# Slot lists of experts 3 to 31 from a table in DRAM, filled by indirect scatters, in a mixture-of-experts layer

## The diff under test

For experts 3 to 31 the list products of each round are gone. VectorE makes for each token and each of its 4 choices a pair (token, gate) and its row in a DRAM table `slot_table` of 80 x 32 rows of 8 bytes, in three steps inside expert 0's round (`chosen_pairs`). GpSimd zeroes the table and then issues 16 indirect scatters of 128 pairs each, then expert 2's gather, waits for the scatters, and loads the table into `slot`. VectorE makes all indices at once (`index_slots`) and copies one column in each round. Expert 2 keeps its list by products. Expert 1's tokens alone are listed by four products ahead of expert 0's first unit, so its gather is issued earlier; expert 0's list moves behind its unit 7. The stores of `h1_rows` move from SyncE's queue to ScalarE's. At the start the halo rows are loaded before the first rows of x, the second scaling of the pooling weights stands before the first halo addition, and the counts of the warming products change (20 to 24 at the start, 3 to 8 smaller ones before expert 0's rows are picked, 8 to none before expert 1).

```diff
@@ -39,6 +39,7 @@
 ABSENT = 4096
+LISTED = 3
 MORE = -(-SEQ // S) - 1
@@ -54,12 +55,11 @@
 DEPTH = 3
-WARM = 20
+WARM = 24
 WARM_ROUTE = 5
...
 WARM_CHOSEN = 6
-WARM_PLACE = 3
-WARM_SECOND = 8
+WARM_PLACE = 8
 FILLED = 2
@@ -148,6 +148,7 @@
         acc_dram = nc.dram_tensor("acc_rows", [SEQ + P, D], F32, kind="Internal").ap()
+        slot_dram = nc.dram_tensor("slot_table", [S * E, 2], F32, kind="Internal").ap()
         gub_dram = nc.dram_tensor("gu_bias_parts", [NB, E, 2 * F], BF16, kind="Internal").ap()
@@ -189,7 +190,11 @@
         sidx_all = sb("sidx_all", [P, E], I32)
+        gidx_all = sb("gidx_all", [P, E], I32)
         sidx = sb("sidx", [P, 1], I32)
+        pairs = sb("pairs", [P, NT, TOPK, 2])
+        place_of = sb("place_of", [P, NT, TOPK])
+        row_of = sb("row_of", [P, NT, TOPK], I32)
         gu_bias = sb("gu_bias", [P, BANK], BF16)
@@ -236,6 +241,9 @@
         slot_x = sb("slot_x", [P, 2])
+
+        chosen_at = xt[:].rearrange("p k s -> p (k s)")[:, 0:NT * TOPK * E].rearrange("p (t k e) -> p t k e", t=NT, k=TOPK)
+        there = ht[:].rearrange("p k s -> p (k s)")[:, 0:NT * TOPK * E].rearrange("p (t k e) -> p t k e", t=NT, k=TOPK)
 
...
@@ -468,6 +487,9 @@
 
+        tokens_1 = ps_gu[0:S, 3, 0:PARTS]
+        listed_0 = ps_y[0:S, 1, 0:2 * PARTS]
+
         last_sums = (ps_gu[:, 2:4], ps_t[:], ps_y[:], ps_gu[:, 0:2])
@@ -477,10 +499,10 @@
 
-            load_rows(0)
             sp.dma_start(halo[0:META, :], meta).then_inc(halo_landed, 16)
...
                 sp.dma_start(halo[t * HALO:(t + 1) * HALO, :], x[0, t * P - HALO:t * P, :]).then_inc(halo_landed, 16)
+            load_rows(0)
             for h in range(2):
@@ -519,7 +541,6 @@
                 sp.wait_ge(h1_ready, t + 1)
-                sp.dma_start(h1_dram[t * P:(t + 1) * P, :], h1[:, t, :]).then_inc(h1_stored, 16)
                 sp.dma_start(acc_dram[t * P:(t + 1) * P, :], h1[:, t, :]).then_inc(acc_stored, 16)
@@ -671,6 +692,8 @@
                 copy_turned(turned[:, t % 2], ps_gu[:, 2 * (t % 2):2 * (t % 2) + 2, :]).then_inc(h1_copied, 1)
+                act.wait_ge(h1_ready, t + 1)
+                act.dma_start(h1_dram[t * P:(t + 1) * P, :], h1[:, t, :]).then_inc(h1_stored, 16)
 
@@ -713,7 +736,7 @@
                         high_part(1, (GU, unit[1]))
-                    if first and unit == (GU, KD - 1):
+                    if second and unit == (GU, 3):
                         act.wait_ge(gates_turned, 1)
@@ -721,6 +744,7 @@
                         act.wait_ge(y_free, e - 1)
+                        act.wait_ge(slots_landed, 16)
                         weigh(slot[0:S, e - 2:e - 1, 1] if isinstance(e, int) else slot[0:S, bass.ds(e - 2, 1), 1])\
@@ -827,8 +852,11 @@
             pool.sem_inc(y_free, 1)
+            pool.wait_ge(zeros_set, 2)
+            nc.gpsimd.dma_start(slot_dram.rearrange("(s e) c -> s (e c)", s=S), xg[0:S, 0:2 * E]).then_inc(table_zeroed, 16)
 
             last_row, last_sum = pool.to_reg(SEQ - 1), pool.to_reg(SEQ + P - 1)
+            last_slot = pool.to_reg(S * E - 1)
 
@@ -865,11 +893,6 @@
                 nc.gpsimd.memset(part[:, :, S:MC].bitcast(F32), 0.0).then_inc(spare_set, 1)
-            pool.wait_ge(h1_stored, 16 * NT)
-            pool.wait_ge(acc_stored, 16 * (NT + 1))
-            pool.wait_ge(half_turned, 2)
-            for part in (ht_high, ht_low):
-                nc.gpsimd.memset(part[:, :, S:MC].bitcast(F32), 0.0).then_inc(spare_set, 1)
             pool.wait_ge(most_ready, 2)
@@ -886,13 +909,32 @@
                 pool.wait_ge(h1_stored, 16 * NT)
-                pool.wait_ge(gidx_ready, listed_e1)
+                if turned_e is None:
+                    pool.wait_ge(tokens_indexed, listed_e1)
+                else:
+                    pool.wait_ge(gidx_ready, listed_e1)
                 if turned_e is not None:
...
 
-            gather_ahead(0, 3, None)
+            pool.wait_ge(table_zeroed, 16)
+            gather_ahead(0, 1, None)
+            pool.wait_ge(acc_stored, 16 * (NT + 1))
+            pool.wait_ge(half_turned, 2)
+            for part in (ht_high, ht_low):
+                nc.gpsimd.memset(part[:, :, S:MC].bitcast(F32), 0.0).then_inc(spare_set, 1)
+            pool.wait_ge(pair_tokens, NT)
+            pool.wait_ge(pairs_ready, 2)
+            for t in range(NT):
+                for k in range(TOPK):
+                    nc.gpsimd.indirect_dma_start(
+                        out=slot_dram, out_offset=bass.IndirectOffsetOnAxis(ap=row_of[:, t, k:k + 1], axis=0),
+                        in_=pairs[:, t, k, :], in_offset=None, bounds_check=last_slot, oob_is_err=False)\
+                        .then_inc(pairs_stored, 16)
             gather_ahead(1, 9, 1)
+            pool.wait_ge(pairs_stored, 16 * NT * TOPK)
+            nc.gpsimd.dma_start(slot[0:S, LISTED:, :],
+                                slot_dram.rearrange("(s e) c -> s e c", s=S)[:, LISTED:, :]).then_inc(slots_landed, 16)
             with pool.Fori(2, E - 1) as e:
@@ -973,8 +1015,8 @@
             scale_weights(0)
+            scale_weights(1)
             halo_in(0)
-            scale_weights(1)
             halo_in(1)
@@ -983,6 +1025,9 @@
             last.then_inc(small_cast, 1)
+            for t in range(NT):
+                nc.vector.tensor_scalar(pairs[:, t, :, 0], cst[:, C_TOK:C_TOK + 1].to_broadcast([P, TOPK]),
+                                        float(P * t - ABSENT), None, ALU.add).then_inc(pair_tokens, 1)
 
@@ -1081,6 +1126,10 @@
                 dve.wait_ge(gidx_ready, 1 if isinstance(e, int) and e == 1 else e * 3 + 1)
+                if isinstance(e, int) and e == 1:
+                    nc.vector.tensor_scalar(sidx_e, token, float(ABSENT), cst[0:S, C_SPARE:C_SPARE + 1],
+                                            ALU.add, ALU.min).then_inc(gidx_ready, 2)
+                    return
                 nc.vector.tensor_scalar(gidx[0:S], token, float(ABSENT), None, ALU.add).then_inc(gidx_ready, 1)
@@ -1099,7 +1148,8 @@
                 dve.wait_ge(hot_used, 2)
-                nc.vector.tensor_reduce(slot[0:S, 0, :], listed, AX.X, ALU.add).then_inc(gidx_ready, 1)
+                nc.vector.tensor_reduce(slot[0:S, 0, :], listed_0.rearrange("p (c q) -> p c q", c=2), AX.X, ALU.add)\
+                    .then_inc(gidx_ready, 1)
                 dve.wait_ge(gidx_ready, 4)
@@ -1107,6 +1157,8 @@
                 .then_inc(hot32_ready, 1)
+            one_hot(place[:, :, 1:2]).then_inc(tokens_hot, 1)
+            nc.vector.tensor_copy(val[:, :, 0:PARTS], value[:, :, 1, 0, :]).then_inc(tokens_hot, 1)
 
@@ -1139,6 +1191,46 @@
             nc.vector.tensor_copy(tally[:], count[:]).then_inc(most_ready, 1)
+            dve.wait_ge(tokens_listed, 1)
+            nc.vector.tensor_reduce(slot[0:S, 1, 0:1], tokens_1, AX.X, ALU.add).then_inc(tokens_read, 1)
+            dve.wait_ge(tokens_read, 1)
+            nc.vector.tensor_scalar(gidx[0:S], slot[0:S, 1, 0:1], float(ABSENT), None, ALU.add).then_inc(tokens_indexed, 1)
+
+            def chosen_pairs(step):
+
+                if step == 0:
+                    dve.wait_ge(acc_stored, 16 * (NT + 1))
+                    dve.wait_ge(h1_stored, 16 * NT)
+                    nc.vector.tensor_tensor(chosen_at, topf[:, :, 0:TOPK].unsqueeze(3).to_broadcast([P, NT, TOPK, E]),
+                                            experts.unsqueeze(1).to_broadcast([P, NT, TOPK, E]), ALU.is_equal)\
+                        .then_inc(table_step, 1)
+                    dve.wait_ge(table_step, 1)
+                    nc.vector.tensor_tensor(there, chosen_at, place[:].unsqueeze(2).to_broadcast([P, NT, TOPK, E]),
+                                            ALU.mult).then_inc(table_step, 1)
+                if step == 1:
+                    dve.wait_ge(table_step, 2)
+                    nc.vector.tensor_reduce(place_of[:], there, AX.X, ALU.add).then_inc(table_step, 1)
+                    dve.wait_ge(table_step, 3)
+                    nc.vector.scalar_tensor_tensor(out=place_of[:], in0=place_of[:], scalar=float(E),
+                                                   in1=topf[:, :, 0:TOPK], op0=ALU.mult, op1=ALU.add)\
+                        .then_inc(table_step, 1)
+                    dve.wait_ge(table_step, 4)
+                    nc.vector.tensor_scalar(row_of[:], place_of[:], float(-E), None, ALU.add).then_inc(pairs_ready, 1)
+                if step == 2:
+                    nc.vector.tensor_tensor(there, chosen_at, gate[:].unsqueeze(2).to_broadcast([P, NT, TOPK, E]),
+                                            ALU.mult).then_inc(table_step, 1)
+                    dve.wait_ge(table_step, 5)
+                    nc.vector.tensor_reduce(pairs[:, :, :, 1], there, AX.X, ALU.add).then_inc(pairs_ready, 1)
+
+            def index_slots():
+
+                dve.wait_ge(slots_landed, 16)
+                dve.wait_ge(gidx_ready, 9)
+                nc.vector.tensor_scalar(gidx_all[0:S, LISTED:], slot[0:S, LISTED:, 0], float(ABSENT), None, ALU.add)\
```

(62 more changed lines are left out.)

## The program it belongs to

```python
def _moe(x, router_w, router_b, wgu, bgu, wd, bd):
    xt = x.reshape(t, d)
    logits = (jnp.einsum('td,ed->te', xt, router_w, preferred_element_type=F32) + router_b.astype(F32))
    top_v, top_e = lax.top_k(logits, TOP_K)
    gates = jax.nn.softmax(top_v, axis=-1)
    ...
    def _expert_block(args):
        xb, e = args
        gu = xb @ wgu[e] + bgu[e]
        gate = jnp.minimum(gu[:, :D_EXPERT], SWIGLU_LIMIT)
        up = jnp.clip(gu[:, D_EXPERT:], -SWIGLU_LIMIT, SWIGLU_LIMIT)
        hdn = (up + 1.0) * gate * jax.nn.sigmoid(gate * SWIGLU_ALPHA)
        return hdn @ wd[e] + bd[e]

    ys = lax.map(_expert_block, (row_x, block_e)).reshape(n_rows, d)
    ys = ys * row_gate[:, None].astype(ys.dtype)
    out = jax.ops.segment_sum(ys, row_tok, num_segments=t + 1)[:t]
```

## Baseline

| | before |
|---|---|
| time, median of 3 runs (lowest to highest) | 1201.33 us (1200.7 to 1206.78) |
| the profiled execution: time, span | 1204.75 us, 1203.0 us |
| busy of the span: PE, PEld, DVE, ACT, POOL | 98%, 80%, 89%, 72%, 18% |
| HBM traffic | 364 GB/s over the span, 380 GB/s from 200 to 1100 us |
| chain that ended last, by engine | PE 94%, DVE 2%, DMA 2% |
| granted clock, 10 to 20 us, 80 to 90 us, 200 to 1130 us | 0.66, 0.83, 1.00 |
| PE busy, 80 to 90 us | 7.63 of 10 us |

### Profiler output for the unedited kernel

One profiled execution on the slowest core, in us unless ns is written; L12 is line 12 of the kernel. 1 busy time (PEld: TensorE's weight loads), 2 busy tenths in 40 slices (PEclk: granted clock), 3 DMA queues, 4 the chain that ended last, 5 costly groups with the idle time before them and its releaser, 6 DMA issues.

```text
span 1203.0 us, 18307 instructions
## 1 busy us (share of the span) xinstructions
PE 1182.0 (98%) x5791; PEld 961.2 (80%) x5793; DVE 1071.5 (89%) x818; ACT 861.8 (72%) x558; POOL 212.8 (18%) x104
## 2 busy tenths in 40 slices
PE   8999999999999999999999999999999999999995
PEld 7878888888888888888888888888888888888883
DVE  5869999999999999999999999999999999999896
ACT  2556777777777777777777777777777777777773
POOL 0010222112222210222221112222210222221100
PEclk8999999999999999999999999999999999999998
DMA  9998999999999999999999999999999999999962
GB/s 340 409 370 335 353 379 351 383 399 392 341 352 399 410 364 401 389 380 380 364 387 367 374 387 351 368 364 374 348 408 353 394 400 381 386 394 391 335 214 71
DMA packets 88467, 437.28 MB, mean 364 GB/s; under 512 B 12858, under 2 KB 14778, under 8 KB 55680
## 3 DMA queue, kind: packets, MB, share of 16 engines
q1 hardware_dynamic: 79024, 418.07, 89.9%
q0 software_dynamic: 8704, 17.28, 6.4%
q10 hardware_dynamic: 720, 1.70, 0.5%
HBM read 421.93 MB, written 16.32 MB: 364 GB/s over the span
## 4 chain that ended last, share of the span: by engine, by line
PE 94%; DVE 2%; DMA 2%; issue 0%; SPq 0%; DVEq 0%; POOLq 0%; ACT 0%
PE ps_gu L416 20%; PE ps_gu L417 19%; PE ps_gu L419 19%; PE ps_y L434 10%; PE ps_y L436 9%; PE ps_y L440 9%; PE ps_t L393 3%; DMA xg<-h_rows,gidx 1%; DVE low L1029 1%; PE ps_gu L1380 1%; PE ps_gu L401 1%; PE ps_y L1394 1%; PE ps_t L1394 1%; DMA halo_rows<-in_x 1%; PE ps_gu L386 0%
## 5 line engine op out<-in xcount | busy, mean ns | idle before, releaser
L1029 DVE TENSOR_TENSOR low<-gu_ring,high 128x2048 fp32r<-128x2048 f32 x260 | 593.1, 2289 | 57.8 <-ACT high L643 57.3
L643 ACT ACTIVATE high<-gu_ring 128x2048 fp32r<-128x2048 f32 x260 | 498.7, 1919 | 160.7 <-PE ps_gu L419 126.6
L416 PE MATMUL ps_gu<-high,xt_high 128*128 128x512 f32 x1024 | 409.4, 400 | 0.1
L417 PE MATMUL ps_gu<-low,xt_high 128*128 128x512 f32 x1024 | 400.2, 391 | 0.0
L1029 DVE TENSOR_TENSOR low<-wd_ring,high 128x2048 fp32r<-128x2048 f32 x124 | 283.8, 2289 | 36.8 <-ACT high L643 36.8
L643 ACT ACTIVATE high<-wd_ring 128x2048 fp32r<-128x2048 f32 x124 | 237.8, 1918 | 75.4 <-PE ps_gu L419 75.4
L419 PE MATMUL ps_gu<-high,xt_low 128*128 128x512 f32 x1024 | 274.4, 390 | 0.0
L416 PEld LDWEIGHTS ps_gu<-high,xt_high 128*128 128x128 f32 x1024 | 193.1, 189 | 44.6 <-issue 7.0
L419 PEld LDWEIGHTS ps_gu<-high,xt_low 128*128 128x128 f32 x1024 | 192.4, 188 | 41.2
L417 PEld LDWEIGHTS ps_gu<-low,xt_high 128*128 128x128 f32 x1024 | 193.1, 189 | 37.4
L834 POOL DMA_INDIRECT xg<-h_rows,gidx x31 | 62.5, 2016 | 811.6 <-issue 811.6
(11 more groups left out here) (196 smaller groups left out, 557.5 us busy)
## 6 DMA issues: line engine op xcount, KB each, us to landing
gu_ring<-in_moe_wgu SPq DMA_DIRECT2D x256, 1024.0 KB, 7.7
wd_ring<-in_moe_wd SPq DMA_DIRECT2D x124, 1024.0 KB, 7.4
gu_ring<-in_moe_wd SPq DMA_DIRECT2D x4, 1024.0 KB, 8.7
acc_rows<-h SPq DMA_DIRECT2D x5, 512.0 KB, 17.4
xin<-in_x SPq DMA_DIRECT2D x4, 512.0 KB, 9.6
h_rows<-h SPq DMA_DIRECT2D x4, 512.0 KB, 16.7
gu_bias<-gu_bias_parts SPq DMA_DIRECT2D x128, 3.0 KB
gu_ring<-acc_rows SPq DMA_DIRECT2D x4, 512.0 KB, 7.9
```

The source lines that it names most:

```text
L416: nc.tensor.matmul(ps_gu[0:MC, n, :], xt_high[:, k, :], high[:, s, cols], start=False, stop=False)
L417: nc.tensor.matmul(ps_gu[0:MC, n, :], xt_high[:, k, :], low[:, s, cols], start=False, stop=False)
L643: nc.scalar.activation(high[:, ring_slot(e, unit), :], raw(e, unit), ACT.Copy).then_inc(high_ready, 1)
L1029: nc.vector.tensor_tensor(low[:, s, :], raw(e, unit), high[:, s, :].bitcast(F32), ALU.subtract)\
```

## On the chip

About level: a run takes 0.48% more time than it did.

| | before | after |
|---|---|---|
| time, median (lowest to highest), 17 runs each | 1202.98 us (1199.63 to 1208.23) | 1212.05 us (1204.35 to 1215.35) |
| ratio to before, 95% interval | | 1.0048 [1.003, 1.0066] |
| the profiled execution: time, span, mean granted clock | 1204.75, 1203.0 us, 0.991 | 1205.73, 1203.8 us, 0.991 |
| busy: PE, PEld, DVE, ACT, POOL | 98%, 80%, 89%, 72%, 18% | 98%, 79%, 88%, 72%, 21% |

The changed kernel is slower by 0.3 to 0.7%, about 6 us by the ratio. The medians lie further apart, 9 us: the executions of both kernels fall into groups by their mean granted clock, and the median of the changed kernel lies in the slower of its two groups (eight from 1204.35 to 1207.40 us at 0.990 to 0.992, nine from 1212.05 to 1215.35 us at 0.980 to 0.985).

A forecast was written before the change was run, and what follows sets the result against it. TensorE was taken to set the pace in the rounds of experts 2 to 30. Savings of about 12.5 us net of the pair operations, against a 5 us wait, were rounded to -8: 1193 us, range 1184 to 1216.

The forecast's parts named there:

- The list products cost TensorE 0.24 us a round: Rounds of experts 2 to 30: a list delays TensorE 0.24 us a round, so 29 rounds without it give 7 us.
- The scatters begin near 75 us: GpSimd in expert 0's round: 16 scatters begin near 75 us, ahead of expert 2's gather, whose rows are needed about 112.
- At 2.0 us each the scatters end near 107 us: Before expert 2's round: scatters end near 107, rows land near 119, so TensorE waits some 5 us, once.
- a little clock lost: Behind TensorE's wait for expert 2's rows: a small loss of granted clock, given no size of its own.
- An indirect transfer may cost GpSimd by its rows: Scatters: 128 rows against 64 hold GpSimd 3.5 us or more each, giving 1219 us; chance of slower overall 0.22.
- The front saves 4 us at expert 1's gather and 2 to 3 us at the start: Before expert 2's round: earlier indices save 4 us at expert 1's gather; warming products and reordered start save 2 to 3.
- The pair operations cost 1 us: VectorE in expert 0's round: the new pair operations cost perhaps 1 us.

## Afterwards

### Why the prediction was wrong

It forecast 1193 us, a gain of 8 us, as the likeliest case; the kernel became about 6 us slower (ratio 1.0048 [1.003, 1.0066]).

**The main cause.** GpSimd needed 41.3 us to issue 16 indirect scatters (76.80 to 118.05 us), and both expert 2's gather and the slot table stood behind them. TensorE waited 11.4 us for expert 2's rows and then ran at half clock, 1.2 GHz, for some 6 us more, which cost 3.0 us: 14.4 us in all, more than everything that the change saves. With all scatters kept, but the gather issued between them and the table due one round later, both waits were gone and the kernel took 1192.90 us, 0.9935 of before [0.9905, 0.9964]. So it is when the scatters' results are due, not the scatters, that loses the time. With the gather moved alone the kernel took 1203.36 us, as VectorE then stood 9.8 us for the table and TensorE 9.6 us for VectorE.

**Step by step.** Each step of the prediction is given in short and then judged.

- *The list products cost TensorE 0.24 us a round, 7 us in 29 rounds.* Right: 7.9 us, from 1007.66 to 999.75 us for the 29 rounds of experts 2 to 30.
- *The scatters begin near 75 us, and expert 2's rows are needed near 112 us.* Right: 76.80 us, and TensorE was ready at 112.5 us.
- *At 2.0 us each the scatters end near 107 us, the rows land near 119 us, and TensorE waits some 5 us.* This step failed. The mechanism was right and the size was not. Each scatter took 2.29 us on average and another 0.30 us passed before the next, which makes 2.59 us, 16 times, so they ended at 118.05 us, 11 us later than forecast. The rows were only 5 us later than forecast, near 123.8 us, because they landed 5.5 us after the gather's issue where the prediction had left 12 us: by luck one error took back half of the other. The prediction's own figures, 119 against 112 us, make a wait of 7 us and not of 5. And the half clock behind the wait cost 3.0 us where "a little clock lost" had stood. The wait with its half clock cost 14.4 us instead of 5. The timeline of before had gathers of 1.41 to 3.12 us, so one fixed price was already doubtful; it had no indirect issues in a row that could have shown the 0.30 us. The step also had only one thing hang on the scatters in earnest; the table, due at the same time, would have held the kernel up by itself.
- *An indirect transfer may cost GpSimd by its rows, 128 against 64; then 3.5 us or more each, and 1219 us.* The kernel did come out slower through late scatters, but not for this reason: with VectorE idle, a scatter of 128 pairs took 0.97 us and a gather of at most 80 rows of 4 KB 1.02 us. The rows landed 11.4 us late, not 30.
- *The front saves 4 us at expert 1's gather and 2 to 3 us at the start.* This term was too large as well. In the one execution of the kernel before that was profiled, it holds: with the table taken out and the new front kept, the profiled execution began expert 2's round at 117.48 instead of 124.23 us. But that execution of the kernel before had a granted clock of 0.66 from 10 to 20 us and 0.83 from 80 to 90 us, and a mean of 0.991. The five fastest of its executions have a mean of 0.994 to 0.996 and took 1198.84 to 1200.39 us; with the new front alone the three fastest took 1197.17 to 1198.41 us. That is 2 us, and the medians were the same (0.9996 [0.9965, 1.0027]). The forecast took a loss of one execution for a loss of all; as none of the fastest executions of the kernel before was profiled, this is read from their mean clocks.
- *The pair operations cost 1 us.* 0.6 us, with everything else that the table adds (expert 2's round begins at 118.12 us with both waits gone, at 117.48 us without the table).

The sum with the measured terms: -2 (front), -7.9 (rounds), +0.6 (pairs), +14.4 (wait and clock) is +5.1 us, beside about 5.8 us by the ratio.

**What the wait does not explain.** Some executions of every kernel, the one before too, take about 8 us longer than its fastest. A theory that the wait for expert 2's rows makes them fell: with that wait filled by 50 products of no use, three of ten executions still took 1212 us and more, and with no scatters and no such wait at all, seven of ten stood some 8 us above the other three. The one that was profiled, with the wait filled, had the granted clock at 0.50 from 50 to 66 us, after TensorE had been busy for 1.51 and 1.40 us of the two stretches of 2 us ahead of it, while it waited for the choice of experts. The Trainium skill ("TensorE: Matmul & The Clock Gate", Part 1: The HAM clock gate) names an idle TensorE as what takes its clock to half; the trace agrees at the 11.4 us wait, behind which the granted clock was 0.51. Near 48 us it does not settle the matter: in the profiled execution of the changed kernel TensorE was busy for 1.40 and 1.12 us of the same stretches, less than here, and the clock stayed at 1.00. Why such gaps lower the clock in one execution and not in the next stays open; nothing here was run to settle it.

### What to carry to other kernels

When work moves from every round into one burst on another engine, look at that engine's queue: what stands behind the burst, and when each of its results is due. Price the burst by start to start of neighbouring instructions while the other engines are as busy as they will be, not by the mean duration of one, and count every consumer, as curing the first wait may only uncover the second. And a loss that a profile shows (here a low clock in two stretches) is worth its size only in the executions that have it: compare the profiled execution with the spread of the times and clocks before it goes into a sum.

### What was not expected of the hardware

How long an indirect DMA held GpSimd went with what VectorE did beside it, not with its rows. In the timeline of the changed kernel VectorE works like this beside the 16 scatters, which are alike in shape and run from 76.80 to 118.05 us:

```profile
81.36 1.22 DVE L1237 TENSOR_SCALAR up<-ps_gu 80x1024 f32<-80x1024 f32 x1 [0.98 <-PE ps_gu L438]
82.50 0.81 DVE L1246 TENSOR_TENSOR xt_low<-ps_t,xt_high 128x640 fp32r<-128x640 f32 x1
...
86.30 1.22 DVE L1242 SCALAR_TENSOR_TENSOR up<-glu,up 80x1024 f32<-80x1024 f32 x1
87.43 4.48 DVE L1074 TENSOR_TENSOR low<-gu_ring,high 128x2048 fp32r<-128x2048 f32 x2
...
100.22 2.29 DVE L1074 TENSOR_TENSOR low<-gu_ring,high 128x2048 fp32r<-128x2048 f32 x1 [0.43 <-ACT high L664]
102.94 2.29 DVE L1074 TENSOR_TENSOR low<-wd_ring,high 128x2048 fp32r<-128x2048 f32 x1 [0.43 <-ACT high L664]
...
125.97 0.82 DVE L1246 TENSOR_TENSOR xt_low<-ps_t,xt_high 128x640 fp32r<-128x640 f32 x1 [11.32 <-ACT xt_high L652]
```

The scatters at 81.54 and 82.82 us, beside operations that read PSUM (a `low` began only while the second was under way), and those at 115.80 and 117.08 us, beside a VectorE that did nothing from 114.65 us on, took 0.97 us. The others met `low`, which reads two tiles of SBUF. They took 1.8 to 3.1 us, and one 6.10 us, and all of them but the first ended 0.84 to 0.86 us after a `low` had ended (100.22 and 2.29 make 102.51 us; the scatter of 100.94 us ended at 103.35 us), so that from 98.22 to 106.38 us they started 2.72 us apart, which is the time of a unit. The one of 6.10 us, from 86.66 us on, stood beside three operations that read two tiles of SBUF, with no gap in the timeline (86.30 to 91.91 us). Expert 2's gather took 1.02 us behind the scatters, with VectorE idle, and 2.46 us when it was issued between them. The Trainium skill says in "GPSIMD Engine Reference" (1. Specifications) that GpSimd's SBUF interfaces are shared with VectorE and contend with its instructions "in a 2-port perf mode or with two SBUF inputs"; the trace agrees, with 0.97 against 1.8 to 6.1 us. No run took VectorE's work away from beside the scatters, so the sharing is read from the timeline and not isolated.
